# Rebuilding the opening of a fused two-block transformer kernel: token-wise square sums, scaled memory tokens, products placed between tiles

## The diff under test

The square sums of mem, x and ctx are taken from the token-major tiles by ACT with an accumulating Square, in place of squares of the transposed tiles and matmuls with ones. The memory tokens are loaded in two halves, scaled by their reciprocal root on DVE before they are transposed (into banks 4 to 7), and their high and low parts are taken straight from PSUM with the gain as a factor. DVE takes one of the two low halves of the first weight block, and POOL starts the second block with one half less behind it. PE does 10, 8 and 4 products of ones at three places. The spread of the second norm and the columns of small vectors stand between the tiles of v_me, the ctx transposes between those of qk_mb, and the tables between those of v_mb. The norm of x is applied while v_me runs. The gathered bias table is loaded after v_mb's results are taken, and the fold matrix and half of the gate bias are made by DVE before the first w_mod products.

```diff
     w_in, w_kv = a["w_in"][0], a["w_mem_kv"][0]
-    plan.add("boot_mem", b4=2, b5=2, b6=1)
-    norm("n_mem", TO_U)
+    plan.add("boot_mem", b6=1)
+    plan.add("n_mem", u=KD)
...
-    norm("n_mix", TO_U)
...
-    plan.add("ctx_sums", sq=KD, sums=KD, b4=1)
...
@@ SyncE @@
-            sp.dma_start(tok[:, 0, :, :], a["mem"][0].rearrange("(t p) n -> p t n", p=P)).then_inc(tok_ready[0], 16)
+            for tt in range(2):
+                sp.dma_start(tok[:, 0, tt, :], a["mem"][0, tt * P:(tt + 1) * P, :]).then_inc(mem_ready[tt], 16)
...
+                if st is stream[1]:
+                    tokens(2, "ctx_2")
@@ GpSimd @@
+                elif st is stream[0]:
+                    low_half(st, 0, 0, 0)
+                    pool.wait_ge(lo_ready, 2)
+                    for t in range(2):
+                        low_half(st, 0, 1, t)
@@ ScalarE @@
+            def token_sum(n, tt):
+
+                act.activation(work[:, 2 * tt:2 * tt + 2, :].rearrange("p s t -> p (s t)"), tok[:, n, tt, :], ACT.Square,
+                               accum_out=tok_sum[:, n, tt:tt + 1]).then_inc(tok_summed, 1)
...
-            squares("n_mem", lambda k: y[:, k, :], lambda k: [(taken[4 + k // 2 % 2], k // 4 + 1)])
-            mean_root("n_mem", S, KD)
...
+            for tt in range(2):
+                act.wait_ge(mem_ready[tt], 16)
+                token_sum(0, tt)
+                token_root(tok_rms[:, 0, tt:tt + 1], 0, tt, tt + 1)
             split(0)
+            act.wait_ge(taken[6], 1)
+            for k in range(KD):
+                act.wait_ge(boot_done, 2 + k % 4)
+                if k >= 4:
+                    act.wait_ge(u_ready, k - 3)
+                act.activation(u_hi[:, k, 0:S], bank[4 + k % 4][:, k // 4 * S:(k // 4 + 1) * S], ACT.Identity,
+                               scale=col[:, COL["g_mem"] + k:COL["g_mem"] + k + 1]).then_inc(u_part, 1)
             split(1)
...
+            def beside_norm(st, i, c):
+
+                hi_tiles("n_mix", S, S, range(0, 2) if c == 0 else range(2, KD))
+                memory_rows(st, i, c)
+
+            gemm("v_me", beside_norm)
@@ VectorE @@
+            for tt in range(2):
+                dve.wait_ge(tok_root, tt + 1)
+                link(dve.reciprocal(tok_rstd[:, tt:tt + 1], tok_rms[:, 0, tt:tt + 1]))
+                dve.tensor_scalar(tok[:, 0, tt, :], tok[:, 0, tt, :], tok_rstd[:, tt:tt + 1], None, ALU.mult).then_inc(tok_scaled, 1)
...
+            dve.wait_ge(hi_ready, 2)
+            dve.tensor_tensor(st0.half(1, w_lo[0]), st0.half(1, raw[0]), st0.half(1, w_hi[0]).bitcast(f32), ALU.subtract) \
+               .then_inc(lo_ready, 1)
+            for k in range(KD):
+                dve.wait_ge(u_part, k + 1)
+                dve.scalar_tensor_tensor(u_lo[:, k, 0:S], bank[4 + k % 4][:, k // 4 * S:(k // 4 + 1) * S],
+                                         col[:, COL["g_mem"] + k:COL["g_mem"] + k + 1], u_hi[:, k, 0:S].bitcast(f32),
+                                         ALU.mult, ALU.subtract).then_inc(u_ready, 1)
@@ TensorE @@
+            def keep_clock(n):
+
+                for _ in range(n):
+                    pe.matmul(bank[0][:, 0:P], ones[:, :], ones[:, :], start=True, stop=True)
...
+            keep_clock(10)
             pe.wait_ge(const_ready, 16)
-            tokens_in(0, "boot_mem")
-            pe.wait_ge(set_ready, 2)
-            column_sums("n_mem", S, False)
...
+            keep_clock(8)
+            pe.wait_ge(tok_scaled, 2)
+            for q in range(4):
+                if q == 2:
+                    claim("boot_mem", 6, 1)
+                tokens_in(0, 4 + q, (q, q + 4))
+            keep_clock(4)
             gemm("k_me", features(*u_of(mem_cols), S), u_tile("n_mem"))
...
+            gemm("v_me", token_rows(0, 2, beside_memory))
+
+            def beside_qk(m):
+
+                if m in (3, 5):
+                    if m == 3:
+                        pe.wait_ge(tok_ready[2], 16)
+                    for q in range(m - 3, m - 1):
+                        claim("boot_rest", 4 + q % 2, q // 2)
+                        tokens_in(2, 4 + q % 2, (2 * q, 2 * q + 1))
+
+            gemm("qk_mb", features(*u_of(x_cols), S, after=beside_qk), u_tile("n_mix"), unrolled=True)
...
+            gemm("v_mb", token_rows(S, 2, beside_values))
             gemm("q_sw", features(*u_of(x_cols), S))
```

More of the change, by code:

```diff
@@ L244, in make_plan @@
     w_in, w_kv = a["w_in"][0], a["w_mem_kv"][0]
-    plan.add("boot_mem", b4=2, b5=2, b6=1)
-    norm("n_mem", TO_U)
+    plan.add("boot_mem", b6=1)
+    plan.add("n_mem", u=KD)
     gemm("k_me", cols(w_kv, 0), 2)
-    plan.add("boot_x", b4=2, b5=2, b6=1)
+    plan.add("boot_x", b4=2, b5=1, b6=1, b7=1)
+    plan.add("n_mix", diag=1, bc=1, xn=KD, u=KD)
     gemm("v_me", cols(w_kv, 512), 2, gpb=1, banks=(0, 2), token_major=True)
-    norm("n_mix", TO_U)
     gemm("qk_mb", cols(w_in, 0), 4, mod=1)
-    plan.add("boot_rest", b4=2, b5=4, b6=2)
+    plan.add("boot_rest", b4=4, b5=4)
     gemm("v_mb", cols(w_in, 1024), 2, gpb=1, banks=(0, 2), mod=1, token_major=True)
-    plan.add("ctx_sums", sq=KD, sums=KD, b4=1)
     gemm("q_sw", cols(w_in, 1536), 2, mod=1)
@@ L370, in two_blocks @@
         ctx_rms = sb("ctx_rms", [P, S // P])
+        tok_sum = sb("tok_sum", [P, 3, 2])
+        tok_rms = sb("tok_rms", [P, 2, 2])
+        tok_rstd = sb("tok_rstd", [P, 2])
         first_sum = sb("first_sum", [P, 32])
@@ L494, in two_blocks @@
         taken = [sem(f"taken{b}") for b in range(8)]
-        tok_ready = [sem(f"tok_ready{n}") for n in range(3)]
+        mem_ready = [sem(f"mem_ready{n}") for n in range(2)]
+        tok_ready = {1: sem("x_ready"), 2: sem("ctx_ready")}
+        tok_summed = sem("tok_summed")
+        tok_root = sem("tok_root")
+        tok_scaled = sem("tok_scaled")
         const_ready = sem("const_ready")
@@ L763, in _, with tokens @@
             sp.dma_start(const[:, :], a["shape_const"][:, 0:N_CONST]).then_inc(const_ready, 16)
-            sp.dma_start(tok[:, 0, :, :], a["mem"][0].rearrange("(t p) n -> p t n", p=P)).then_inc(tok_ready[0], 16)
+            for tt in range(2):
+                sp.dma_start(tok[:, 0, tt, :], a["mem"][0, tt * P:(tt + 1) * P, :]).then_inc(mem_ready[tt], 16)
             body(stream[0], 0)
-            for n, name in ((1, "x"), (2, "ctx_2")):
-                if n == 2:
-                    load_rows(sp, False)
+            def tokens(n, name):
                 sp.dma_start(tok[:, n, :, :], a[name][0].rearrange("(t p) n -> p t n", p=P)).then_inc(tok_ready[n], 16)
+            tokens(1, "x")
+            load_rows(sp, False)
             sp.dma_start(hot[:, :, :], a["shape_hot"].rearrange("b (v n) -> b v n", v=2)).then_inc(rel_ready, 16)
@@ L1019, in mean_root, with hi_tiles @@
                    .then_inc(taken[4], 1)
-            def hi_tiles(name, w, t0):
-                for k in range(KD):
+            def hi_tiles(name, w, t0, tiles=range(KD)):
+                for k in tiles:
                     act.wait_ge(xn_ready, plan.at(name, "xn") + k + 1)
@@ L1106, in silu_tiles @@
                 return evac
-            squares("n_mem", lambda k: y[:, k, :], lambda k: [(taken[4 + k // 2 % 2], k // 4 + 1)])
-            mean_root("n_mem", S, KD)
-            split(0)
-            split(1)
-            hi_tiles("n_mem", S, 0)
-            act.wait_ge(taken[6], 1)
+            def token_sum(n, tt):
+                act.activation(work[:, 2 * tt:2 * tt + 2, :].rearrange("p s t -> p (s t)"), tok[:, n, tt, :], ACT.Square,
+                               accum_out=tok_sum[:, n, tt:tt + 1]).then_inc(tok_summed, 1)
@@ new lines, in token_root @@
+            def token_root(dst, n, first, last):
+                act.wait_ge(tok_summed, 2 * n + last)
+                act.activation(dst, tok_sum[:, n, first:last], ACT.Sqrt, bias=eps[:, 0:1], scale=1.0 / D).then_inc(tok_root, 1)
+            act.wait_ge(set_ready, 3)
+            act.wait_ge(table_set, table_calls[0] + 1)
+            act.activation(table_pick[:, 0:1], eps[0:1, 0:1], ACT.Sqrt).then_inc(table_set, 1)
+            table_calls[0] += 1
+            for tt in range(2):
+                act.wait_ge(mem_ready[tt], 16)
+                token_sum(0, tt)
+                token_root(tok_rms[:, 0, tt:tt + 1], 0, tt, tt + 1)
@@ new lines, in _ @@
+            split(0)
+            act.wait_ge(taken[6], 1)
[5 more added lines that the diff above has]
+                               scale=col[:, COL["g_mem"] + k:COL["g_mem"] + k + 1]).then_inc(u_part, 1)
+            split(1)
+            act.wait_ge(tok_ready[1], 16)
@@ new lines, in _ @@
+            for tt in range(2):
+                token_sum(1, tt)
+            token_root(tok_rms[:, 1, :], 1, 0, 2)
+            gemm("k_me", copy_tiles(k_me, slice(0, S)))
+            memory_rows = copy_rows(v_me, 0, 2)
+            def beside_norm(st, i, c):
+                hi_tiles("n_mix", S, S, range(0, 2) if c == 0 else range(2, KD))
+                memory_rows(st, i, c)
+            gemm("v_me", beside_norm)
```

(109 more changed lines are left out.)

## The program it belongs to

```python
D_MODEL = 1024; SEQ = 256; MEM_LEN = 256; CTX_LEN = 256; RMS_EPS = 1e-6
def rmsnorm(x, g):
    r = lax.rsqrt(jnp.mean(x * x, axis=-1, keepdims=True) + RMS_EPS)
    return x * r * g

def first_block(x, mem, ...):
    h = rmsnorm(x, norm_mix_pre)
    proj = h @ w_in                         # (256, 1024) @ (1024, 5888): q, k, v of three branches, gates
    kv_me = rmsnorm(mem, norm_mem) @ w_mem_kv   # (256, 1024) @ (1024, 1024): k_me, v_me
    # block-local attention (bias of rel_bias), sliding-window attention (sinks), memory attention
    # merged by sigmoid gates, w_out, norm, residual; then up, conv, gelu, down, norm, residual

def second_block(x, c, ctx, c_ctx, w_mod, ...):
    for l in range(2):
        m_lat = silu(c) @ w_mod[l] + b_mod[l]      # shifts, scales and gates of the norms
        m_ctx = silu(c_ctx) @ w_mod[l] + b_mod[l]
        # both token sets (x and ctx): ffn, joint attention with lam, Fourier mix, ffn
    return rms_norm(x_lat, final_g)
```

## Where the time went without the edit

| what | value |
|---|---|
| measured time, median of 3 runs (range) | 2623.83 us (2622.23 to 2624.09) |
| time of the profiled execution, and its span | 2626.33 us, 2624.5 us |
| PE busy | 2553.4 us (97% of the span) |
| DVE, ACT, POOL busy | 1382.0, 1080.3, 1307.4 us |
| PE busy in the first of 40 slices (65.6 us each) | 7 tenths; all others 9 or more |
| PE's wait for the memory tokens at the start | 7.0 us; first transpose at 7.04 us |
| high part of half a block (ACT, 128x1024), mean | 974 ns |
| low part of half a block (POOL, 128x1024), mean | 2185 ns |
| high and low part of an activation tile (ACT, DVE) | 0.38 us, 0.42 us; the product before them on DVE 0.49 us |
| matmuls that PE does in 4 us of the opening at granted clock 1.00 | 35 or 36 |

### One profiled run, no edit

One profiled execution on the slowest core, in us unless ns is written; L12 is line 12 of the kernel. 1 busy time (PEld: TensorE's weight loads), 2 busy tenths in 40 slices (PEclk: granted clock), 3 DMA queues, 4 the chain that ended last, 5 costly groups with the idle time before them and its releaser, 6 DMA issues.

```text
span 2624.5 us, 42467 instructions
## 1 busy us (share of the span) xinstructions
PE 2553.4 (97%) x14916; PEld 2223.8 (85%) x14916; DVE 1382.0 (53%) x3132; ACT 1080.3 (41%) x1959; POOL 1307.4 (50%) x654
## 2 busy tenths in 40 slices
PE   7999999999999999999999999999999999999999
PEld 7869999998788888777788888888888888888999
DVE  3665755368884521455576555665554453545321
ACT  4465467442223342256444222342222342465443
POOL 4517868853444443133344444444444453456886
PEclk9999989999999999999999999999999999999999
DMA  6726645636555432121224444544444452324564
GB/s 201 226 64 191 224 139 185 189 124 192 184 183 146 135 112 81 34 79 63 83 97 146 145 146 130 163 135 144 144 139 120 141 172 93 99 87 145 176 193 127
DMA packets 414310, 365.86 MB, mean 139 GB/s; under 512 B 7533, under 2 KB 412607, under 8 KB 414193
## 3 DMA queue, kind: packets, MB, share of 16 engines
q1 hardware_dynamic: 411752, 359.14, 43.6%
q10 hardware_dynamic: 2440, 5.16, 0.6%
HBM read 363.19 MB, written 1.08 MB: 139 GB/s over the span
## 4 chain that ended last, share of the span: by engine, by line
PE 69%; issue 13%; POOL 11%; DVE 3%; ACT 2%; DMA 1%; POOLq 0%; SPq 0%; ACTq 0%; DVEq 0%
PE bank L2002 58%; POOL w_lo L813 11%; PE bank L2538 2%; PE bank L2578 1%; PE bank L2088 1%; PE bank L2093 1%; PE bank L2089 1%; PE bank L2482 1%; DVE stat L1910 1%; ACT w_hi L863 1%; PE bank L2188 1%; PE bank L2474 1%; PE bank L2214 1%; PE bank L2564 0%; PE bank L2215 0%
## 5 line engine op out<-in xcount | busy, mean ns | idle before, releaser
L813 POOL TENSOR_TENSOR w_lo<-raw,w_hi 128x1024 fp32r<-128x1024 f32 (+3 forms) x558 | 1211.7, 2185 | 1150.1 <-ACT w_hi L863 1149.7
L863 ACT ACTIVATE w_hi<-raw 128x1024 fp32r<-128x1024 f32 (+3 forms) x558 | 532.5, 974 | 1016.9 <-PE bank L2002 711.8
L2002 PE MATMUL bank<-u_hi,w_hi 128*128 128x512 f32 (+1 forms) x2456 | 834.9, 340 | 5.7 <-POOL w_lo L813 2.9
L2002 PE MATMUL bank<-u_lo,w_hi 128*128 128x512 f32 (+1 forms) x2456 | 828.5, 337 | 0.0
L2002 PE MATMUL bank<-u_hi,w_lo 128*128 128x512 f32 (+1 forms) x2456 | 828.5, 337 | 0.0
L2002 PEld LDWEIGHTS bank<-u_hi,w_hi 128*128 128x128 f32 x2456 | 466.8, 190 | 79.3 <-issue 28.6
L2002 PEld LDWEIGHTS bank<-u_hi,w_lo 128*128 128x128 f32 x2456 | 466.8, 190 | 49.1
L2002 PEld LDWEIGHTS bank<-u_lo,w_hi 128*128 128x128 f32 x2456 | 467.0, 190 | 47.6
L1532 DVE SCALAR_TENSOR_TENSOR bank<-mod_raw,cond,bank 128x256 f32<-128x256 f32 x1008 | 401.9, 481 | 18.7 <-DMA mod_raw<-in_w_mod 18.7
L2002 PE MATMUL bank<-hid_hi,w_hi 128*128 128x512 f32 (+1 forms) x880 | 305.6, 347 | 0.1
L2002 PE MATMUL bank<-hid_hi,w_lo 128*128 128x512 f32 (+1 forms) x880 | 305.0, 347 | 0.0
(11 more groups left out here) (274 smaller groups left out, 3386.9 us busy)
## 6 DMA issues: line engine op xcount, KB each, us to landing
raw<-in_ffn_w_in SPq DMA_DIRECT2D x88, 1024.0 KB, 5.1
mod_raw<-in_w_mod SPq DMA_DIRECT2D x144, 512.0 KB, 4.5
raw<-in_w_in SPq DMA_DIRECT2D x67, 1024.0 KB, 5.1
raw<-in_ffn_w_out SPq DMA_DIRECT2D x56, 704.0 KB, 4.7
raw<-in_w_ffn_up SPq DMA_DIRECT2D x22, 1024.0 KB, 5.1
raw<-in_w_attn_out SPq DMA_DIRECT2D x8, 1024.0 KB, 5.2
raw<-in_w_o SPq DMA_DIRECT2D x8, 1024.0 KB, 5.2
raw<-in_w_ffn_down SPq DMA_DIRECT2D x8, 704.0 KB, 4.7
```

The costliest lines, as they stand in the source:

```text
L813: pool.tensor_tensor(st.half(t, w_lo[slot]), st.half(t, block), st.half(t, w_hi[slot]).bitcast(f32), ALU.subtract).then_inc(lo_ready, 1)
L863: act.activation(st.half(t, w_hi[(st.first + c) % 2]), st.half(t, raw_of(st, n)), ACT.Copy).then_inc(hi_ready, 1)
L2002: ins = pe.matmul(dst, s, v, start=first and n == 0, stop=final and n == 2)
```

## Timing with the edit

About level: a run takes 0.45% less time than it did.

The changed kernel takes 2611.70 us, median of 5 runs (2608.62 to 2613.77), against 2623.83 us before. The ratio is 0.9955, with a 95% interval of 0.9942 to 0.9968: faster by 12 us, less than half of the 26 us forecast. The profiled execution took 2613.06 us, its span (from its first to its last instruction) is 2611.3 us.

What follows compares the result with a forecast made beforehand. PE, busy 97% of the span, was taken to bound the kernel. Gains of 10.3 + 2 + 7.6 + 10, about 30 us, less 3 to 5 given back, left 26 us: 2598 us predicted, range 2591 to 2607.

Steps and rivals of the forecast that it cites:

- the rest: Tables and ctx, after qk_mb's first product: waits about 4 us, low clock 2, ctx sums 3.47, perhaps 1 more; together 10 us.
- Give-back: Opening: 3 to 5 us lost again to faster weight needs on full DMA engines and DVE work sharing v_me and qk_mb.
- Start: Opening up to k_me's first product: it would start at about 13.6 us instead of 23.92, 10.3 us earlier.
- this term of 2 us: First block of k_me: about 6 us instead of 8.2 with a warm PE, 2 us more gained.
- Second norm: Between v_me and qk_mb: of 6.3 us only the 0.7 us spread stays, and about 2 us low clock goes; together 7.6 us.
- what leaves PE's line there is worth its full length, since later stages only start earlier: Opening: time taken from PE there would reach the kernel's end in full, about 26 us after the give-back.
- The way it could have gone to the other side: Three stages: PE waits at banks 4 and 5 and for weights, some 8 us each, giving about 2628 us; slower had chance 0.02.

## Afterwards

### Why the prediction was wrong

**The opening: its shape was right, its size right only in one pair of traces.** The forecast was that PE, which bounds this kernel, would be rid of 14 us of column sums, of waits at three places and of low-clock stretches behind them, in all 30 us, of which 3 to 5 would be given back inside the opening to loads. The first product of the attention moved from 144.11 to 117.42 us: 26.7 us, where 26 were forecast. That this is within a microsecond is partly luck, in two ways. The steps missed by 2 us one way and by 2.8 the other: 19.9 us were forecast up to the first product of qk_mb and 17.9 came, 6 us were forecast for the rest less the give-back and 8.8 came. And the old opening isn't always that long: in three kernels with the old opening and an unused tile added, the attention starts at 143.37, 141.62 and 138.77 us, so the gain is 20 to 27 us. With its new tiles put where they move no other, the changed kernel gained 21.7 us by the medians (17 to 25), less than the 26 forecast. Which term of the sum was too large by how much, the runs don't show beyond the steps that follow.
- Start: 10.3 us were forecast up to the first product of k_me, 9.05 came (23.92 to 14.87 us). PE waited there for the low half that VectorE makes: it took 2.61 us, and the split had begun only at 10.17 us, when the first weight block had landed. The first block then took 5.85 us instead of 8.33, as said (8.2 and 6), as matmuls went at 0.12 us from the start, where before the first ones went at 0.21. That held in the profiled execution of the changed kernel; in two kernels that have the same products of ones and differ only in where tiles lie, the granted clock was 0.50 at 16 to 18 us and the block took 7.33 and 7.36 us. So this term of 2 us came in one trace of three, in the others it was 1.
- Second norm: together with the start, 19.9 us were forecast at the first product of qk_mb, 17.9 came (58.73 to 40.82 us).
- Give-back: seen, as PE waits 2.4 us for the low part of a weight block. Its load takes 6.49 us with the DMA engines full (share 1.07 at 92 us), PE is busy 1.63 of 4 us, and its granted clock falls to 0.58 in the next 4 us, so it works in part at the lower of its two levels, 1.2 GHz.

**The step that failed: "what leaves PE's line there is worth its full length, since later stages only start earlier."** They started earlier and then ran slower. The main cause of the measured outcome, 12 us gained where 26 were forecast, is that the change adds three small tiles in the middle of the allocation (`tok_sum`, `tok_rms` and `tok_rstd`, whose three lines the cut diff above leaves out), which moves every tile behind them by 96 bytes; TensorE's 512-wide matmuls that stream those tiles then take 0.700 us for three instead of 0.680. In the three stages that multiply the gated hidden values of 512 tokens that is 122.59 us instead of 119.12 each, in two others (attention output and mixer output) 1.2 us each, 12.8 us of the 13.5 that went missing between the two traces. An unused tile of 96 bytes at the same place, in the kernel before and with nothing else changed, made it 14.6 us slower (ratio 1.0045, 1.0027 to 1.0063) with the same 122.59 us in each of the three stages. TensorE's 512-wide matmuls on tiles that didn't move stayed at 0.227 us apiece in every trace. And the changed kernel with its three tiles put where they move nothing took 2599.49 us beside 2621.16 (ratio 0.9920, 0.9903 to 0.9936), with 119.12 us in each. By these medians putting the tiles out of the way is worth 9.6 us (21.7 less 12.1), which the intervals don't tell from 12.8; what is then left of the shortfall, about 4 us, is the opening's own. The prediction priced operations and waits of the diff and took the lines that declare tiles as free.

**The way it could have gone to the other side** was put as waits at banks 4 and 5 behind VectorE's w_mod products. No such wait shows: PE's largest wait in the new opening is 2.4 us, for the low part of a weight block.

**What was not the cause.** The granted clock is 1.00 in the slow stages of the slower kernels too. And the loss in these five stages doesn't hang on the new opening, since the old opening with tiles moved by 96 bytes shows all of it and the new opening with unmoved tiles none.

**What stays open** is what in the address counts. Shifts of 0 and 512 bytes give 0.680 us for three matmuls of 512 columns, 64 give 0.687, 128 give 0.697 and 96 give 0.700. In all these kernels the weight tiles stayed at their place, so the runs don't tell whether the start of the streamed tile counts by itself or against the weights read at the same time. The 512 bytes stand on one run. The Trainium skill says in TensorE: Matmul & The Clock Gate, section Step-by-step: what each phase is for, that PE has two independent read ports into SBUF, so that loading the next weights takes nothing from the running matmul. No run here tests the ports. The runs show that the spacing of the matmuls isn't the same at every start address of the streamed tile; whether reads get in each other's way, and which, they don't show.

### What to carry to other kernels

Read the allocations in a diff as closely as the instructions: a small tile declared in the middle moves all behind it, and here 96 bytes cost half of what a rebuilt opening had gained. Declare new small tiles last, or in a region that others don't lie behind, and keep the tiles that TensorE streams in long runs where they were found fast; here a shift by 512 bytes left the matmuls as fast as they were and one by 128 didn't. When a gain shrinks on its way to the end, set the start times of the same work in both traces side by side: a lag that grows evenly through some stages, with the engine busy and the clock full, is a rate that changed and not a wait. And take a gain that is read from two traces with the spread of such traces beside it: here the same opening ended up to 5.3 us apart.

### What the runs showed of the hardware that was not expected

- The spacing of 512-wide matmuls depends on the start address of the streamed tile: 0.227 us apiece at the old place or 512 bytes on, 0.233 at 96 bytes on, while those that stream a tile which didn't move stay at 0.227. In the changed kernel the three products of a group are regular but unequal, which the exact starts show: 0.230, 0.232 and 0.238 us. The Trainium skill's page SBUF — State Buffer, section Operand start alignment, lets an fp32 operand start at any multiple of 4 bytes and calls that legality, not speed. The runs agree that such starts are legal, and show that they aren't equally fast.
- For 256-wide matmuls a shift can help: moved by 64 bytes, the stage that multiplies the gated hidden values of the first block took 62.51 us instead of 63.59, while at 96 it took the same 63.59.
- A w_lo half on DVE took 2.61 us, longer than POOL's 2.36 for the other half in the same microseconds. A pass of DVE over 128x1024 with one source took 0.75, one over 128x512 with two sources, a bank and a tile, 0.69, which makes about 1.4 us for 1024 columns by an estimate from that. What held the w_lo pass up isn't shown.
